# The layer norm's sum of squares: eight chunks to TensorE, or four operands partly added by GpSimd

## The edit

In layers two to four (l > 0) chunks 0 to 3 are squared into f32 temporaries, and GpSimd adds them by two pair adds and one add that writes bf16; chunks 4 and 5 are added by one such add; chunks 6 and 7 go alone as before, in bf16. Each of the four results goes through one matmul with ones. The first layer keeps its eight. A woven matmul of chunk c stood at lag c + 3 (3 to 10); the four stand at lags 8, 9, 9 and 10. The temporaries are of the ring of nine that the other stages use.

```diff
+GROUPS = [(0, 1, 2, 3), (4, 5), (6,), (7,)]
...
+        groups = GROUPS if l > 0 else [(c,) for c in range(NCH)]
...
+                if x["alone"]:
+                    x["sq"] = summed[i]["sq"] = bts.take()
+                else:
+                    x["sq"] = summed[i]["sq%d" % group.index(c)] = tmps.take()
+                    x["sq"].until = ("xa", (si, l, tl.t, i))
                 do("norm_square", x)
+                if not x["alone"] and c == group[-1]:
+                    summed[i]["sq"] = bts.take()
+                    do("norm_add", summed[i])
...
-                            follow(si, l + 1, tn, lambda c: c + 1, lambda c: c + 3, NCH + 2, NCH + 3)
+                            follow(si, l + 1, tn, lambda c: c + 1, lambda i: GROUPS[i][-1] + (5 if i == 0 else 4 if i == 1 else 3), NCH + 2, NCH + 3)
...
-                    q.wait_ge(*at("xsq", (it["si"], it["l"], tl.t, c)))
-                    mm = pe.matmul(PSB[pst.index][:, 0:tl.n], ONESB[:], BTS[it["sq"].index][:, 0:tl.n], start=(c == 0), stop=(c == NCH - 1))
+                    if len(group) == 1:
+                        q.wait_ge(*at("xsq", (it["si"], it["l"], tl.t, group[0])))
+                    else:
+                        q.wait_ge(*at("xa", (it["si"], it["l"], tl.t, i)))
+                    mm = pe.matmul(PSB[pst.index][:, 0:tl.n], ONESB[:], BTS[it["sq"].index][:, 0:tl.n], start=(i == 0), stop=(i == it["parts"] - 1))
...
-                    act.activation(BTS[it["sq"].index][:, 0:tl.n], x_of(si, tl, c), AF.Square).then_inc(up("xsq", (si, l, tl.t, c)), 1)
+                    sq = BTS[it["sq"].index] if it["alone"] else TMPS[it["sq"].index]
+                    act.activation(sq[:, 0:tl.n], x_of(si, tl, c), AF.Square).then_inc(up("xsq", (si, l, tl.t, c)), 1)
...
+                elif what == "norm_add":
+                    si, l, tl, i, group = it["si"], it["l"], it["tl"], it["i"], it["group"]
+                    sq = [TMPS[it["sq%d" % k].index][:, 0:tl.n] for k in range(len(group))]
+                    for k in range(2, len(group), 2):
+                        q.wait_ge(*at("xsq", (si, l, tl.t, group[k - 1])))
+                        pool.tensor_tensor(sq[k - 2], sq[k - 2], sq[k - 1], op=ALU.add).then_inc(up("xs", (si, l, tl.t, i, k - 2)), 1)
+                        q.wait_ge(*at("xsq", (si, l, tl.t, group[k + 1])))
+                        pool.tensor_tensor(sq[k], sq[k], sq[k + 1], op=ALU.add).then_inc(up("xs", (si, l, tl.t, i, k)), 1)
+                        q.wait_ge(*at("xs", (si, l, tl.t, i, k)))
+                    q.wait_ge(*at("xsq", (si, l, tl.t, group[-1])))
+                    q.wait_ge(*free(it["sq"]))
+                    pool.tensor_tensor(BTS[it["sq"].index][:, 0:tl.n], sq[0], sq[len(group) // 2], op=ALU.add).then_inc(
+                        up("xa", (si, l, tl.t, i)), 1)
```

More of the change, by code:

```diff
@@ L214, in norm_steps, with sums @@
         whole = Item(si=si, l=l, tl=tl)
-        squared = [Item(si=si, l=l, tl=tl, c=c) for c in range(NCH)]
+        groups = GROUPS if l > 0 else [(c,) for c in range(NCH)]
+        whole.about["parts"] = len(groups)
+        summed = [Item(si=si, l=l, tl=tl, i=i, parts=len(groups), group=group) for i, group in enumerate(groups)]
         def square(c):
+            i = [c in group for group in groups].index(True)
+            group = groups[i]
+            x = Item(si=si, l=l, tl=tl, c=c, alone=len(group) == 1)
             def step():
-                x = squared[c]
-                x["sq"] = bts.take()
+                if x["alone"]:
[3 more added lines that the diff above has]
+                    x["sq"].until = ("xa", (si, l, tl.t, i))
                 do("norm_square", x)
+                if not x["alone"] and c == group[-1]:
+                    summed[i]["sq"] = bts.take()
+                    do("norm_add", summed[i])
             return step
-        def sums(c):
+        def sums(i):
             def step():
-                if c == 0:
+                x = summed[i]
+                if i == 0:
                     whole["pst"] = psum_att.take()
                     whole["pst"].until = ("xn", (si, l, tl.t, NCH - 1))
-                x = squared[c]
                 x["pst"] = whole["pst"]
-                x["sq"].until = ("sums", (si, l, tl.t, c))
+                x["sq"].until = ("sums", (si, l, tl.t, i))
                 do("norm_sums", x)
@@ L246, in apply @@
             return step
-        return [square(c) for c in range(NCH)], [sums(c) for c in range(NCH)], factor, [apply(c) for c in range(NCH)]
+        return [square(c) for c in range(NCH)], [sums(i) for i in range(len(groups))], factor, [apply(c) for c in range(NCH)]
     for k in range(NSLOTS):
@@ L594, in follow @@
                     weave.after(squares_at(c), squares[c], tag)
-                    weave.after(sums_at(c), sums[c], tag)
+                for i in range(len(sums)):
+                    weave.after(sums_at(i), sums[i], tag)
                 weave.after(factor_at, factor, tag)
@@ L639 @@
                "d_set", "d_wmt", "d_wms", "d_bgh", "a_se",
-               "xsq", "sums", "nr_ln", "nr_rs", "xn",
+               "xsq", "xa", "xs", "sums", "nr_ln", "nr_rs", "xn",
                "sq", "r_ln", "rs", "qk", "kf", "v", "v_out",
@@ L852, in _ @@
                 if what == "norm_sums":
-                    tl, pst, c = it["tl"], it["pst"], it["c"]
-                    if c == 0:
+                    tl, pst, i, group = it["tl"], it["pst"], it["i"], it["group"]
+                    if i == 0:
                         q.wait_ge(*free(pst))
-                    q.wait_ge(*at("xsq", (it["si"], it["l"], tl.t, c)))
-                    mm = pe.matmul(PSB[pst.index][:, 0:tl.n], ONESB[:], BTS[it["sq"].index][:, 0:tl.n], start=(c == 0), stop=(c == NCH - 1))
-                    mm.then_inc(up("sums", (it["si"], it["l"], tl.t, c)), 1)
+                    if len(group) == 1:
[3 more added lines that the diff above has]
+                    mm = pe.matmul(PSB[pst.index][:, 0:tl.n], ONESB[:], BTS[it["sq"].index][:, 0:tl.n], start=(i == 0), stop=(i == it["parts"] - 1))
+                    mm.then_inc(up("sums", (it["si"], it["l"], tl.t, i)), 1)
                 elif what == "qk_proj":
@@ L1057, in _ @@
                     sums = PSB[pst.index][:, 0:tl.n]
-                    q.wait_ge(*at("sums", (si, l, tl.t, NCH - 1)))
+                    q.wait_ge(*at("sums", (si, l, tl.t, it["parts"] - 1)))
                     act.activation(sums, sums, AF.Ln, bias=EPSC[:, 0:1], scale=1.0 / D).then_inc(up("nr_ln", (si, l, tl.t)), 1)
```

## The computation

```python
def _rmsnorm(x, w):
    xf = x.astype(jnp.float32)
    r = lax.rsqrt(jnp.mean(xf * xf, axis=-1, keepdims=True) + EPS)
    return (xf * r).astype(x.dtype) * w

for l in range(DEPTH):                       # DEPTH = 4
    xn = _rmsnorm(x, norm_w[l])
    h = jnp.einsum("btd,de->bte", xn, w_in[l])     # columns of q, k, v, gates, conv, MLP
    ...                                            # attention, short conv, spatial gate
    m = gates[0] * a + gates[1] * b + gates[2] * c
    x = x + jnp.einsum("btd,de->bte", m, w_o[l])
```

## Where the time went without the edit

| | |
|---|---|
| median of 3 runs | 3014.86 us (3012.23 to 3017.51) |
| profiled execution | 3015.47 us |
| its span, slowest core | 3013.9 us (the cores: 2999.3 to 3013.9) |
| granted TensorE clock, mean of that core | 0.988 |
| busy: TensorE matmul | 2884.4 us, 96% |
| busy: VectorE, GpSimd, ScalarE | 1299.4, 1227.7, 1154.0 us |
| chain that ended last | TensorE 88%, VectorE 3%, DMA 3% |
| matmuls of line 857 | 192 |

### Its profile

The page is one execution under the profiler, slowest core; times in us unless marked ns, Lnnn a source line. Parts: engine busy times, 40 slices in busy tenths (PEclk is TensorE's granted clock), DMA queues, the critical chain, the costliest instruction groups (busy, mean ns, idle before and its releaser), DMA issues.

```text
span 3013.9 us, 56159 instructions; the slowest of 8 cores (2999.3 to 3013.9 us)
## 1 busy us (share of the span) xinstructions
PE 2884.4 (96%) x18308; PEld 1573.5 (52%) x18308; DVE 1299.4 (43%) x2691; ACT 1154.0 (38%) x2198; POOL 1227.7 (41%) x1298
## 2 busy tenths in 40 slices
PE   5999999998699999999999999999999999999999
PEld 2556676655355555555555555455545555554554
DVE  2534535434353255235424533452364246425633
ACT  4434435342352254236325423532362244225321
POOL 1642643425164326425431732343253317333542
PEclk8999999999899999999999999999999999999999
DMA  9555556879946444634644454844354453535442
GB/s 176 98 100 91 112 108 113 146 149 166 189 79 121 81 83 77 125 66 84 117 78 85 95 95 95 175 98 85 69 97 96 82 101 62 110 65 102 81 88 69
DMA packets 72568, 309.54 MB, mean 103 GB/s; under 512 B 17120, under 2 KB 31456, under 8 KB 42976
## 3 DMA queue, kind: packets, MB, share of 16 engines
q0 software_dynamic: 45024, 263.34, 49.4%
q1 hardware_dynamic: 27264, 42.61, 4.5%
HBM read 557.96 MB, written 19.15 MB: 191 GB/s over the span
## 4 chain that ended last, share of the span: by engine, by line
PE 88%; DVE 3%; DMA 3%; issue 3%; ACT 2%; POOL 1%; SPq 0%; DVEq 0%; ACTq 0%; POOLq 0%
PE ps L846 52%; PE ps L1016 13%; PE ps L1029 8%; PE ps L984 4%; PE ps L947 4%; PE ps L906 1%; PE ps L937 1%; PE ps L882 1%; PE ps L857 1%; DMA WMT<-wspt 1%; DMA WMTS<-wsps 1%; DVE xnT L1190 1%; POOL bt L1425 1%; DVE tmp L1176 1%; DMA home<-xp 1%
## 5 line engine op out<-in xcount | busy, mean ns | idle before, releaser
L846 PE MATMUL ps<-xnT,ring 128*128 128x384 bf16 (+5 forms) x9888 | 1888.5, 338 | 71.9 <-DVE KTe L1199 22.2
L846 PEld LDWEIGHTS ps<-xnT,ring 128*128 128x128 bf16 x9888 | 926.2, 98 | 850.0 <-issue 146.2
L1349 DVE SCALAR_TENSOR_TENSOR tmp<-tmp,ps 128x384 f32<-128x384 f32 (+3 forms) x552 | 321.2, 583 | 839.8 <-ACT tmp L1158 574.5
L1158 ACT ACTIVATE tmp<-ps,BGH 128x384 f32<-128x384 f32 (+3 forms) x552 | 333.1, 604 | 827.9 <-PE ps L846 816.5
L1483 POOL TENSOR_TENSOR tmp<-tmp 128x384 f32<-128x384 f32 (+3 forms) x184 | 192.9, 1049 | 523.8 <-DVE tmp L1349 523.7
L1425 POOL TENSOR_TENSOR bt<-PA,home 128x512 bf16<-128x512 f32 x296 | 368.6, 1270 | 91.8 <-ACT PA L1101 91.0
L1376 POOL DMA_DIRECT2D ring<-wp x240 | 135.7, 566 | 624.1 <-PE ps L871 245.0
L1029 PE MATMUL ps<-MBR,ring 128*128 128x384 bf16 (+3 forms) x1472 | 277.9, 339 | 2.7 <-POOL MBR L1483 2.7
L1483 POOL TENSOR_TENSOR MBR<-tmp 128x384 bf16<-128x384 f32 (+3 forms) x184 | 194.0, 1055 | 200.3 <-DVE tmp L1349 198.3
L1043 ACT ACTIVATE tmp<-ps 128x384 f32<-128x384 f32 (+3 forms) x200 | 99.2, 496 | 341.9 <-PE ps L846 339.4
L1029 PEld LDWEIGHTS ps<-MBR,ring 128*128 128x128 bf16 x1472 | 141.3, 98 | 117.8 <-issue 4.1
(11 more groups left out here) (108 smaller groups left out, 2353.0 us busy)
## 6 DMA issues: line engine op xcount, KB each, us to landing
ring<-wp POOLq DMA_DIRECT2D x132, 1024.0 KB, 7.8
ring<-wp POOLq DMA_DIRECT2D x96, 1152.0 KB, 9.4
ring<-wp POOLq DMA_DIRECT2D x12, 512.0 KB, 5.1
home<-xp SPq DMA_DIRECT2D x32, 192.0 KB, 7.7
yp<-tmp SPq DMA_DIRECT2D x32, 192.0 KB, 3.6
home<-xp SPq DMA_DIRECT2D x16, 256.0 KB, 7.8
home<-biasall SPq DMA_DIRECT2D x4, 1024.0 KB, 27.2
sko<-ck SPq DMA_DIRECT2D x4, 960.0 KB, 11.5
```

Source lines behind the costliest of these rows:

```text
L846: mm = pe.matmul(out, w[:, k, c0:c0 + nc_], xnT[:, k, cols], start=(k == 0), stop=(k == NCH - 1))
L1158: act.activation(TMPS[tg.index][:, 0:tl.n], PSB[psg.index][:, 0:tl.n], AF.Tanh, bias=BGH[:, bcol:bcol + 1], scale=0.5).then_inc(up("tgh", ...
L1349: dve.scalar_tensor_tensor(tg[:, 0:n], tg[:, 0:n], 1.0, PSB[it["psa"].index][:, 0:n], op0=ALU.add, op1=ALU.mult).then_inc(up("tg", key), 1)
```

## A guess before measuring

TensorE was taken to bound the kernel where the change acts: 12.4 us of removed matmuls less 2 us given back, some 10 us off, gives 3004.5 us (0.34% below), 2999 to 3012 in 8 of 10 cases.

## Measured

New time over old: 0.9953, so close to no change.

The changed kernel takes 3000.17 us (median of 5 runs, 2998.92 to 3001.55) against 3014.86 us before. One of the five runs of before (3440.4 us) was disturbed, and all ratios and all medians from here on leave such runs out, so that before has 3013.94 us. The changed kernel takes 13.8 us less, ratio 0.9953, 95% interval 0.9937 to 0.9969, which is 9 to 19 us.

The account below looks back on a forecast made before the run.

Parts of the forecast that it names:

- TensorE bounds the place, and a matmul with ones costs its pitch: Output projection: four matmuls removed from each of 18 tiles, 0.16 us each at 384 columns, 0.22 at 512, save 12.4 us.
- The adds are free on GpSimd and arrive in time: Changed norms: four GpSimd adds a tile, about 1 us each, beside TensorE; chunk 3's chain 3.3 us against four 1.3 us steps.
- Some 2 us are given back, as shorter steps leave VectorE behind: Output projection steps lose one matmul, VectorE falls further behind, the second tile's norm comes later: 2 us in all.
- nothing was put down for the place: Output projection: TensorE's steps were taken to follow each other without a gap; moving the matmuls later got no term.
- The other side: GpSimd's adds and later VectorE make TensorE wait 0.8 us at 18 norms, 14 us against 12.4: 3017 us; slower, chance 0.05.

## Afterwards

### Why the prediction was right, and the term that it missed

The main cause is TensorE's time for the 72 matmuls that went. It shows where the change acts, at nine layer starts: the stretches from the first matmul of a layer's output projection to the v projection of the second tile in the next layer, three in each of the three groups of tokens. They took 330.3 us before and 317.8 us after. With everything else of the change kept and four matmuls with ones put back in each of the 18 norms they took 327.7 us, and the kernel 3007.53 us instead of 3000.17.

- **TensorE bounds the place, and a matmul with ones costs its pitch (12.4 us).** Right. The pitch is the time from one start to the next. In the third group of tokens, where TensorE never waited for a square and its waits for the applied norm stayed the same, each layer start went from 39.28 to 37.77 us, and 4 x 0.162 + 4 x 0.216 is 1.51 us. Before, such a matmul of 512 columns starts at 2725.08 and its follower at 2725.30, 0.22 us later, with a granted clock of 1.00, the 2.4 GHz level. The Trainium skill ("TensorE: Matmul & The Clock Gate", section "Wait — 56ns, not 53.3ns?") states 215.7 ns from start to start for 512 columns at that level, and the trace agrees.
- **The adds are free on GpSimd and arrive in time.** Nearly right. They add 75.5 us of busy time to GpSimd; with the adds left out the nine layer starts became 1.8 us shorter (316.0 us), 1.4 us of it at the one first tile of 128 columns. The prediction gave the chain of residual add, square and two adds four projection steps of 1.3 us; at 128 columns a step is 0.45 us, and TensorE waited 1.05 us there. VectorE is not slowed by the adds: its residual adds took 692 and 691 ns at 512 columns and 556 at 384, before and after. The Trainium skill ("GPSIMD Engine Reference", section "1. Specifications") says that GpSimd shares its SBUF interfaces with VectorE and names contention with VectorE instructions in a 2-port perf mode or with two SBUF inputs; VectorE's residual adds here read one full operand from PSUM, and no contention shows.
- **Some 2 us are given back, as shorter steps leave VectorE behind.** Right in kind and size, and wrong in the place. In the second group TensorE lost 0.32 us a layer to the wait for the applied norm before and 1.03 us after (from start to start), which is 2.1 us over three layers; in the two other groups it did not change. The prediction read 11.2 us of such waits as the second tile's k projection; that sum is of the whole kernel, and what grew stands at the first tile's k projection. It did not shrink when the adds were left out (1.27 us a layer), and it fell to 0.38 us when four matmuls were put back. VectorE had no idle time there, with applies and residual adds one behind the other, so its own queue makes the wait. GpSimd's sums cost some 2 us more: 1.4 us from start to start at the narrow tile, and 0.24 us a layer in the second group. These last save nothing when they go, as TensorE then waits longer for the applied norm.
- **The step that failed: nothing was put down for the place.** The prediction took the matmuls to follow each other without a gap. They did not everywhere: in the second group one matmul with ones waited 0.52 us at each layer for a square that was only just made, and at the narrow tile of the first group such waits came to 1 us. The prediction did not use the 14.5 us that TensorE waited for squares in the whole kernel; most of it belongs to the start, but 3.1 us lie at the changed norms, and counted from start to start they cost 4.6 us. With eight matmuls as before and only moved to the later place the kernel took 3009.51 us, 3.0 us below before on its chip, and the nine starts were 3.6 us shorter. So the nine starts gained 12.5 us and not some 10: 12.4 us of matmuls and 4.6 us of waits for squares went, and 2.1 us of waits for the applied norm and 2.1 us for GpSimd's sums came, which leaves 12.8, close to what was measured.
- **The time.** 3004.5 us was forecast and 3000.17 measured, inside 2999 to 3012. Of the 4.3 us between, 2.1 us are what the nine starts gained beyond the forecast. The other 2.2 us lie outside them, in stages with unchanged work and in the spread of the kernel before. They are smaller than the cores' own differences at the start of the kernel (7 us), and no run here shows a cause in the change for them.
- **The other side.** It was put at waits of 0.8 us in each norm. They are real at the old lags: with the sum of four chunks and the sum of two each taken at the last chunk's lag plus 3, TensorE waited for GpSimd's sum in all 18 norms, 28.0 us together, and the kernel took 3027.98 us, 0.55% more than before. In the second group each core had such a wait of 2.66 us at all three layer starts, and at two of them the granted clock then fell to the 1.2 GHz level for 3.4 us. The further lag, two steps and one, is what makes the grouping a gain.

### What to carry to other kernels

Where TensorE has no gaps, a reduction matmul costs its pitch, and partial sums on an engine that idles in that stage save it; what decides is where the consumer (the matmul that reads the sums) is put. It has to stand as many steps back as the longer chain needs, counted in microseconds of the narrowest tile's steps and not in steps. Read the waits of the very instruction that is moved, stretch by stretch: a whole-kernel sum of 14.5 us hid that 3 us of it lay at the place of the change. Count what a wait costs from start to start: one listed at 0.52 us had cost 0.68 us, since the listed figure begins at the end of a pipelined matmul. And compare the counts of matmuls before two timelines are compared, since records can be missing. When the profile's noise comes from the start of the kernel, the same stretch between two marks, summed over the layers, resolves tenths of a microsecond where the whole time resolves several.

### What the runs showed of the hardware that was not expected

A wait of TensorE can cost more than its length: after most waits of 2.66 us, in the kernel with the grouped sums at the old lags, the granted clock fell to the 1.2 GHz level for 3.4 us, and matmuls of 384 columns took 0.32 us instead of 0.16.

ScalarE's square of 512 columns took 628 ns with bf16 output and 630 ns with f32 output, so the wider output costs it nothing. GpSimd's f32 add took 1.27 us at 512 columns with either output type (1266 ns to f32, 1270 ns to bf16) and 1.00 us at 384, and its third, dependent add began 0.14 us after the end of the second (1313.77 + 1.27 to 1315.18 us on core 2 of after), as here:

```profile
1313.77 1.27 POOL L1443 TENSOR_TENSOR tmp<-tmp 128x512 f32<-128x512 f32 x1 [2.23 <-ACT tmp L1074]
...
1315.18 1.27 POOL L1447 TENSOR_TENSOR bt<-tmp 128x512 bf16<-128x512 f32 x1
```
